# Splitting three weight slots further ahead, the last expert's tables in nine pieces, and a place of its own for the last dense h

## What was changed

ScalarE splits the first six slots of the next expert, not three, ahead of the loop's turn: the fourth before the copies of y, the fifth and sixth behind them. The loop body begins with the small Silu and the seventh slot. Before the first expert, three more slots are split at the end of routing. VectorE's order in the loop stays as it was. In the eighth expert the tables are built in nine pieces between low parts of slots (the copy of the current row and the pick matrix among them), with the pick matrix behind slot 28 of the expert where it stood behind slot 13. The last dense step's h goes to `y_lo`'s place (free in the dense block), so that its high part no longer waits for TensorE to be done with the h before; for this, the last two dense steps stand behind the loop on ScalarE and VectorE.

```diff
+        last_hT = [y_lo[:, 0:BANK], y_lo[:, BANK:2 * BANK]]
...
+            def dense_step(n0, s, rounds=0, last=False):
...
                 act.wait_ge(hmul_ready, s + 1 + 2 * rounds)
-                act.wait_ge(slots_used, n0 + 3 + RAW * rounds)
-                act.activation(hT_hi[:, 0:BANK], hmul, ACT.Copy).then_inc(hhi_ready, 1)
+                if not last:
+                    act.wait_ge(slots_used, n0 + 3 + RAW * rounds)
+                act.activation(last_hT[0] if last else hT_hi[:, 0:BANK], hmul, ACT.Copy).then_inc(hhi_ready, 1)
...
                 act.activation(hT_hi[:, 0:BANK], hmul, ACT.Copy).then_inc(hhi_ready, 1)
-                with act.Fori(0, DENSE_STEPS // 2) as r:
+                with act.Fori(0, DENSE_STEPS // 2 - 1) as r:
                     for u in range(2):
                         dense_step(b + 2 + 3 * u, 1 + u, r)
+                for u in range(2):
+                    dense_step(b + 2 + 3 * u, 1 + u, DENSE_STEPS // 2 - 1, last=u == 1)
                 split(b + DENSE_SLOTS + 1)
...
+            AHEAD = 6
+
             def first_slots(it):
                 evacuate_x(it)
-                for i in range(SPLIT):
+                for i in range(AHEAD):
                     split(MOE_BASE + i, it)
...
                 evacuate_x(0, src=GATHER_BANK)
+                for i in range(SPLIT, AHEAD):
+                    split(MOE_BASE + i)
...
                 act.activation(stat[:, 3, 0:1], eps_c[:, 0:1], ACT.Silu)
-                splits(3, 7)
+                splits(AHEAD, 7)
 
                 act.wait_ge(rows_written, 16 * 2 * NT)
                 silu(0)
...
                 hT_high(3)
                 if ahead:
                     evacuate_x(it + 1)
-                    splits(41, 45)
+                    splits(41, 46)
...
@@ -738,6 +746,8 @@
                         act.activation(passing[:, cols], pY[d][:, :], ACT.Copy).then_inc(y_copied, 1)
                     else:
                         act.activation(y_hi[:, cols], pY[d][:, :], ACT.Copy).then_inc(yhi_ready, 1)
+                if ahead:
+                    splits(46, ITEM + AHEAD)
...
-                dense_lo(s + 2 * rounds)
+                dense_lo(s + 2 * rounds, last)
...
-            def dense_lo(s):
+            def dense_lo(s, last=False):
+                hi, lo = last_hT if last else (hT_hi[:, 0:BANK], hT_lo[:, 0:BANK])
                 dve.wait_ge(hhi_ready, s + 1)
-                dve.tensor_tensor(hT_lo[:, 0:BANK], hmul, hT_hi[:, 0:BANK].bitcast(F32),
+                dve.tensor_tensor(lo, hmul, hi.bitcast(F32),
                                   ALU.subtract).then_inc(hlo_ready, 1)
...
-                with dve.Fori(0, DENSE_STEPS // 2) as r:
+                with dve.Fori(0, DENSE_STEPS // 2 - 1) as r:
                     for u in range(2):
                         dense_step(b + 2 + 3 * u, 1 + u, r)
+                for u in range(2):
+                    dense_step(b + 2 + 3 * u, 1 + u, DENSE_STEPS // 2 - 1, last=u == 1)
...
-            def spill_table():
-
+            def here_step():
                 first_two = topf[:, :, 0:TOP_K]
...
+            def from_row_step():
                 step(dve.scalar_tensor_tensor(out=here, in0=row_of, scalar=-NOWHERE, in1=moved, op0=ALU.add,
...
+            def gates_step():
+                step(dve.tensor_copy(gate_of[:, :, :], rt[:, 2:4, :]),
+                     *[dve.tensor_scalar(oh[:, 2 * t, :], oh[:, 2 * t, :], rt[:, 2, t:t + 1], None, ALU.mult)
...
+            def tab_step():
                 step(*[dve.scalar_tensor_tensor(out=tab[:, 0:E, GATE + t], in0=oh[:, 2 * t + 1, :],
...
+            def over_step():
                 step(dve.tensor_scalar(over[:, 0, :], loads, float(P), None, ALU.is_gt))
...
+            def pick_over_step():
                 step(*[dve.scalar_tensor_tensor(out=ohj[:, j, :], in0=over[:, 1, :], scalar=float(j + 1),
...
+            def prod_step():
                 step(*[dve.tensor_tensor(prod[:, j * TAB:(j + 1) * TAB, :],
...
+            def steer_step():
                 step(dve.tensor_reduce(tab[:, E:E + OVER, :].rearrange("p e c -> p (e c)"), prod, AX.X, ALU.add))
...
                 gated(0)
                 splits(10, 13)
                 hT_low(0)
+                table = not ahead and not spill
+                if table:
+                    splits(13, 14)
+                    here_step()
+                    splits(14, 15)
+                    from_row_step()
+                    splits(15, 16)
+                    gates_step()
+                    splits(16, 17)
+                    tab_step()
+                    splits(17, 18)
+                else:
+                    splits(13, 18)
+                gated(1)
+                if table:
+                    splits(18, 20)
+                    over_step()
+                    splits(20, 21)
+                    pick_over_step()
+                    splits(21, 22)
+                    prod_step()
+                    splits(22, 23)
+                    steer_step()
+                    splits(23, 25)
+                else:
+                    splits(18, 25)
+                hT_low(1)
+                splits(25, 27)
                 if not ahead:
                     if spill:
                         dve.wait_ge(pick_turned, turn)
-                    else:
-                        spill_table()
                     dve.tensor_copy(cur[:, 0:1, :], tab[:, bass.ds(it, 1), :]).then_inc(cur_ready, 1)
+                    splits(27, 28)
                     dve.wait_ge(cur_ready, turn + 1)
                     for t in range(NT):
                         last = dve.tensor_scalar(pick[:, t, :], iota[:, :], cur[:, 0, RANK + t:RANK + t + 1],
                                                  cur[:, 0, SEL + t:SEL + t + 1], ALU.is_equal, ALU.mult)
                     last.then_inc(pick_ready, 1)
-                splits(13, 18)
-                gated(1)
-                splits(18, 25)
-                hT_low(1)
-                splits(25, 30)
+                    splits(28, 30)
+                else:
+                    splits(27, 30)
                 gated(2)
...
-                        last = product(pS[2 * t + c][:, :], hT_hi[:, rows], hT_lo[:, rows],
+                        hi, lo = last_hT if final else (hT_hi, hT_lo)
+                        last = product(pS[2 * t + c][:, :], hi[:, rows], lo[:, rows],
                                        two_k(slot_hi(n))[:, ft, cols], two_k(slot_lo(n))[:, ft, cols],
                                        first and ft == 0, final and ft == 1)
```

More of the change, by code:

```diff
@@ L631, in mix @@
                                            ACT.Copy).then_inc(mixhi_ready, 1)
-            def dense_step(n0, s, rounds=0):
+            def dense_step(n0, s, rounds=0, last=False):
                 it = dict(it=rounds, per=RAW)
@@ L912, in mix, with dense_step @@
                 add_residual(OUT_BANK, lambda q: finished(q, 2 * layer, b + MIX_SLOTS), 8 * layer or None)
-            def dense_step(n0, s, rounds):
+            def dense_step(n0, s, rounds, last=False):
                 it = dict(it=rounds, per=RAW)
@@ L968, in spill_table @@
                 dve.tensor_copy(from_row, moved).then_inc(rows_found, 1)
-                step(dve.tensor_copy(gate_of[:, :, :], rt[:, 2:4, :]))
-                step(*[dve.tensor_scalar(oh[:, 2 * t, :], oh[:, 2 * t, :], rt[:, 2, t:t + 1], None, ALU.mult)
+            def gates_step():
+                step(dve.tensor_copy(gate_of[:, :, :], rt[:, 2:4, :]),
+                     *[dve.tensor_scalar(oh[:, 2 * t, :], oh[:, 2 * t, :], rt[:, 2, t:t + 1], None, ALU.mult)
                        for t in range(NT)])
+            def tab_step():
                 step(*[dve.scalar_tensor_tensor(out=tab[:, 0:E, GATE + t], in0=oh[:, 2 * t + 1, :],
```

## The computation

```python
def reference(x, ...):          # x: (1, 256, 1024) float32, two layers
    h = x
    for i in range(2):
        h = h + hybrid_mixer(rmsnorm(h, norm_mix_g[i]), w_in[i], ..., w_out[i])
        hn = rmsnorm(h, norm_ffn_g[i])
        if i % 2 == 0:
            h = h + (silu(hn @ wg) * (hn @ wu)) @ wd           # dense, width 2816
        else:
            h = h + moe_swiglu(hn, router_w, wg, wu, wd)       # 8 experts, top 2, width 3584
    return rmsnorm(h, norm_final_g)

def moe_swiglu(h, router_w, wg, wu, wd):
    top_v, top_i = lax.top_k(h @ router_w, 2)
    gates = softmax(top_v)
    ...                                                        # combine: gates at the chosen experts, else 0
    for e in range(8):
        out = out + combine[..., e:e + 1] * ((silu(h @ wg[e]) * (h @ wu[e])) @ wd[e])
    return out
```

## The kernel as it stood

| | |
|---|---|
| median of three runs | 1359.88 us |
| the profiled execution | 1359.75 us, span 1357.8 us |
| TensorE matmul busy | 1334.4 us (98%) |
| VectorE busy | 1073.5 us (79%) |
| ScalarE busy | 893.9 us (66%) |
| 16 DMA queues' engines | 86.9% by weights and other direct loads, 326 GB/s |
| mean granted TensorE clock | 0.995 |
| high part of a slot, ScalarE | 1.92 us |
| low part of a slot, VectorE | 2.29 us |

### Profiler output for the unedited kernel

The page is one execution under the profiler, slowest core; times in us unless marked ns, Lnnn a source line. Parts: engine busy times, 40 slices in busy tenths (PEclk is TensorE's granted clock), DMA queues, the critical chain, the costliest instruction groups (busy, mean ns, idle before and its releaser), DMA issues.

```text
span 1357.8 us, 18241 instructions
## 1 busy us (share of the span) xinstructions
PE 1334.4 (98%) x6834; PEld 1135.2 (84%) x6834; DVE 1073.5 (79%) x768; ACT 893.9 (66%) x678; POOL 25.2 (2%) x36
## 2 busy tenths in 40 slices
PE   8999999999999999999999999999999999999897
PEld 7989999978888888888888888888888888888785
DVE  5575444465779888888988888898888889888887
ACT  5354333344467777778777777777777777777674
POOL 1100000000010000000000000000000000000020
PEclk9999999999999999999999999999999999999998
DMA  9958777542989999999999999999999999999960
GB/s 335 309 182 262 248 246 247 187 132 86 354 338 408 391 356 383 402 370 357 407 367 379 376 399 365 344 411 382 369 377 389 378 354 411 377 365 389 326 248 33
DMA packets 160278, 442.70 MB, mean 326 GB/s; under 512 B 7520, under 2 KB 52832, under 8 KB 160240
## 3 DMA queue, kind: packets, MB, share of 16 engines
q1 hardware_dynamic: 158224, 435.84, 86.9%
q0 software_dynamic: 2016, 6.34, 1.3%
HBM read 424.85 MB, written 17.30 MB: 326 GB/s over the span
## 4 chain that ended last, share of the span: by engine, by line
PE 92%; DVE 3%; ACT 2%; issue 1%; DMA 1%; DVEq 0%; SPq 0%; ACTq 0%
PE pS L1157 9%; PE pS L1158 9%; PE pS L1159 9%; PE pY L1157 8%; PE pY L1159 8%; PE pY L1158 8%; PE pU L1157 6%; PE pU L1158 6%; PE pU L1159 6%; PE pG L1157 6%; PE pG L1159 5%; PE pG L1158 5%; PE pS L1428 2%; DVE w_lo L766 1%; ACT w_hi L543 1%
## 5 line engine op out<-in xcount | busy, mean ns | idle before, releaser
L766 DVE TENSOR_TENSOR w_lo<-raw,w_hi 128x2048 fp32r<-128x2048 f32 x201 | 458.2, 2289 | 148.5 <-ACT w_hi L543 147.9
L543 ACT ACTIVATE w_hi<-raw 128x2048 fp32r<-128x2048 f32 x201 | 384.4, 1916 | 178.5 <-PE pS L1159 64.7
L766 DVE TENSOR_TENSOR w_lo<-late,w_hi 128x2048 fp32r<-128x2048 f32 x144 | 329.8, 2291 | 53.8 <-ACT w_hi L543 53.1
L543 ACT ACTIVATE w_hi<-late 128x2048 fp32r<-128x2048 f32 x144 | 276.4, 1920 | 104.2 <-PE pS L1159 53.6
L1157 PE MATMUL pS<-w_hi,xT_hi 128*128 128x512 f32 x444 | 173.5, 391 | 0.0
L1158 PE MATMUL pS<-w_lo,xT_hi 128*128 128x512 f32 x444 | 173.3, 390 | 0.0
L1159 PE MATMUL pS<-w_hi,xT_lo 128*128 128x512 f32 x444 | 173.1, 390 | 0.0
L1157 PE MATMUL pY<-w_hi,hT_hi 128*128 128x512 f32 x384 | 150.2, 391 | 0.0
L1159 PE MATMUL pY<-w_hi,hT_lo 128*128 128x512 f32 x384 | 149.6, 390 | 0.0
L1158 PE MATMUL pY<-w_lo,hT_hi 128*128 128x512 f32 x384 | 149.4, 389 | 0.0
L766 DVE TENSOR_TENSOR w_lo<-late_mix,w_hi 128x2048 fp32r<-128x2048 f32 x48 | 110.0, 2291 | 12.8 <-ACT w_hi L543 11.8
(11 more groups left out here) (280 smaller groups left out, 2082.0 us busy)
## 6 DMA issues: line engine op xcount, KB each, us to landing
raw<-in_moe_w_gate_dram SPq DMA_DIRECT2D x64, 1024.0 KB, 7.1
late<-in_moe_w_up_dram SPq DMA_DIRECT2D x64, 1024.0 KB, 7.2
raw<-in_moe_w_down_dram SPq DMA_DIRECT2D x56, 1024.0 KB, 8.2
late<-in_moe_w_gate_dram SPq DMA_DIRECT2D x40, 1024.0 KB, 7.2
late<-in_moe_w_down_dram SPq DMA_DIRECT2D x40, 1024.0 KB, 7.2
raw<-in_moe_w_up_dram SPq DMA_DIRECT2D x24, 1024.0 KB, 7.5
late_mix<-in_moe_w_up_dram SPq DMA_DIRECT2D x24, 1024.0 KB, 7.5
raw<-in_w_in_dram SPq DMA_DIRECT2D x16, 1024.0 KB, 6.9
```

Source lines behind the costliest of these rows:

```text
L543: act.activation(slot_hi(n), slot_raw(n), ACT.Copy).then_inc(hi_ready, 1)
L766: dve.tensor_tensor(slot_lo(n), slot_raw(n), slot_hi(n).bitcast(F32), ALU.subtract).then_inc(lo_ready, 1)
```

## Timing with the edit

Faster: a run takes 0.92% less time than it did.

The changed kernel takes 1347.74 us (median of four runs, 1347.36 to 1348.78) against 1359.87 us (four runs as well): a ratio of 0.9908, 95% interval 0.9891 to 0.9925.

The account below looks back on a forecast made before the run. The prediction took TensorE, busy for 98% of the span, to set the pace, stopping only for late splits; gains of 3.4 + 3.1 + 1.4 = 7.9 us took 1359.9 to 1352.0 us, range 1350.0 to 1355.5 us.

Parts of the forecast that it names:

- The three places: Where TensorE waits for late splits: 6 waits of 0.5 us at loop turns, 3.5 us at tables, 1.5 us behind last dense h.
- Its price, 1363 us: Slower case: table load delays slot 7 and Silu pair about 1.1 us per turn, 3.6 us more; slower given 0.03.
- The tables: Routing tables in the eighth expert: pieces nearly fit VectorE's idle time between splits, gaining 3.1 of 3.5 us.
- The turns: Six loop turns: slots 7 and 8 come ahead of need, removing 2.8 us of waits and slower restarts, some 3.4 us.
- The last dense h: Dense block's end: high and low part no longer wait for TensorE to read the h before, gaining 1.4 of 1.5 us.
- the sum: Gains of turns, tables and last dense h, all on TensorE's path: 3.4 + 3.1 + 1.4 = 7.9 us.

## Afterwards

### Why the forecast had the right side and too small a gain

**The main cause.** The kernel became 12.1 us faster (1359.87 to 1347.74 us), where 7.9 us was forecast, since TensorE no longer stops at three kinds of places where a split slot or a split h came late, and each stop had cost more than the wait recorded for it. Between marks in the traces the tables gave 5.40 us, the six turns 4.65 us and the dense part (a place of its own for the last dense h) 1.79 us; the recorded waits were 3.5, 2.8 and 1.5 us. With the tables cut into pieces alone the kernel took 1353.9 us against 1359.89 us, and with the loop turned alone 1354.23 us; with the dense part alone it took 1358.35 us, which the spread of the runs does not tell from the kernel before. In each of the three the stretch concerned had the length that it has with the whole change, within 0.05 us. (The whole times of the first two hold about 1 us more of gain, from the start of the kernel; see what stays open.)

**What was right.** The three places, that ScalarE's and VectorE's new order holds ahead of TensorE's need, and that nothing takes the gain back in the loop. The prediction feared that the table load, which now stands ahead of the split of the seventh slot of an expert, would hold up that slot and the next; ScalarE does work there without a pause for 8.0 us, but TensorE doesn't wait, and no wait for a split is left at any of the three places. (Its price, 1363 us, was 1359.9 + 3.6 us; the dense part's 1.4 us, which nothing in it takes back, would have made it 1362.1 us.)

**The tables: 3.1 us forecast, 5.4 us measured.** This is the step that failed most. It took the recorded wait of 3.5 us as the upper bound and left 0.4 us of it; it had nothing for a lower clock, nor for the overlap of products that a stop takes away. The stop runs from the start of one product to the start of the next, 3.93 us where 0.227 us is usual: 3.7 us. The next twelve starts then took 4.44 us instead of 2.72 us: 1.7 us, of which the restart is about 0.15 us (at full clock twelve starts behind the same stop took 2.87 us), and the rest goes with the granted clock, which fell to 0.51 (1.2 GHz) behind the stop. Together that is 5.4 us. The clock's part is shown by filling the stop with 15 products of the identity: the slot came no earlier, the clock stayed at 1.00, the stretch was 1.6 us shorter (133.58 us instead of 135.18 us), and the kernel took 1358.41 us against 1359.79 us. A profiled run of the kernel with only the dense part changed has the same unfilled stop of 3.5 us; there the clock happened not to fall, and the stretch was 133.56 us. The Trainium skill, "TensorE: Matmul & The Clock Gate", section "What's actually happening", gives 1.2 GHz as the clock of an idle array; the fall behind this stop agrees, and the run just named shows that it need not follow a stop of this length.

**The turns: 3.4 us forecast, 4.65 us measured.** The step took 0.46 us of recorded wait and 0.1 us of restart for each. In the trace of the kernel before, two products at a turn start 0.85 us apart (633.69 and 634.54 us) instead of 0.227 us, which is 0.62 us: a product's recorded 0.39 us overlaps the next by 0.16 us, and that overlap is lost. The ten starts after it lost 0.17 us more. That is 0.8 us for each turn, and 0.77 us was measured, at full clock throughout.

**The last dense h: 1.4 us forecast, 1.8 us measured.** The same omission: from start to start it was 1.93 us, so 1.7 us beyond the usual 0.227 us, and 0.1 us of restart.

**What the sum did not have.** At the end the kernel loses 0.82 us: ScalarE's sequencer stands for 2.22 us while it passes the skipped loop over extra experts, and the last table load starts 4.8 us behind the last copy of y instead of 2.7 us. This comes with the dense part, whose two steps behind the loop make the program of ScalarE longer; with that part alone the hole was 2.02 us, and with the tables or the turns alone the table load kept its 2.7 us. A packet of 8 KB runs on an instruction queue in the hole, and the whole trace has 14 of them instead of 13, so I take the hole for a fetch of instructions. That is not shown: it was not tried by itself, the views don't say whose packet it is, and in the kernel before a packet of the same queue also runs between the last copy of y and the table load, without such a hole. The Trainium skill, "Runtime: NRT & Kernel Launch", section "Instruction fetch mechanics", says that a taken branch to a target that isn't yet fetched stalls until a DMA has brought it; the packet inside the hole fits that.

**What stays open.** The start was 0.84 us shorter in the trace after, where the change touches nothing: in the trace of the kernel before TensorE's clock was at 0.73 from 12 to 14 us and at 0.50 to 16 us, and after the change at 1.00. In the five other profiled runs, whose code at the start is the same, it was at 1.00 in four, and at 0.74 and 0.50 in one. So it changes from run to run, and this share of the gain between the two traces is chance; how often the kernel before has it was not measured. It may be part of the difference between the 12.1 us of the medians and the three parts less the end (11.84 - 0.82 = 11.0 us). The mean granted clocks of the runs fit that: of 32 further runs of the kernel before, the five at 0.997 took 1358.5 to 1358.9 us and the four at 0.993 took 1361.7 to 1362.1 us, and three of the four runs after the change are at 0.997. Without the 0.84 us the changed kernel would still be faster than the range of the forecast (1350.0 to 1355.5 us) allowed.

### What to carry to other kernels

Price a stop of a streaming TensorE from the start of the last product before it to the start of the first behind it, less the usual step, and add what the next dozen products lose; the row of waits leaves out the lost overlap and the restart, here some 0.3 us on every stop. A stop of some microseconds can also be followed by a lower clock, here in two of three traces, so look at the granted clock in a narrow window behind it: the mean over the span (0.995 here, 0.997 after) hardly shows it. And when steps are taken out of a loop, compare the parts of the program that were not changed, too: here the end lost 0.8 us.

### What was not expected of the hardware

- Fifteen products without use made the kernel 1.4 us faster (0.1 to 2.9 us by the interval); the clock was at 1.00 behind a stop of 3.7 us that they filled. Each took 0.22 us, so 28 of them (6.2 us) overfilled it: TensorE went on 2.5 us later, and the median was 0.7 us higher, within the noise.
- The same unfilled stop of 3.5 us was followed by the lower clock in two profiled runs (0.51 over 3.4 us both times: the kernel before and the kernel with the loop turned alone) and by the full clock in a third (1.00, with the dense part alone).
- ScalarE's sequencer stood 2.0 to 2.2 us on its way past a loop that isn't entered, in both kernels that have the two dense steps behind the loop; they reach the last table load 4.6 and 4.8 us behind the last copy of y, the others 2.7 us.
